# One-pass gelu, and work of each stage begun inside the stage ahead of it, in an encoder layer

### What is the reference?

```python
proj = rms_norm(x, g) @ w_in                 # 512 lru_x, 512 lru_g, 256 q_lat, 128 kv_lat, 32 k_rope
xc = depthwise_conv(lru_x, conv_w, conv_b)   # 4 taps
...                                          # for each direction:
r = sigmoid(xc @ w_a + b_a); i = sigmoid(xc @ w_x + b_x)
log_a = -8.0 * r * softplus(-lam)
u = sqrt(-expm1(2.0 * log_a)) * (i * xc)
h = scan(h * exp(log_a) + u)                 # both directions are added
y_lru = gelu(lru_g) * h_sum                  # jax.nn.gelu, tanh form
q = rms_norm(q_lat) @ w_uq; q_pe = rope(q[..., 64:])
kv = rms_norm(kv_lat) @ w_ukv; k_pe = rope(k_rope)
y_mla = softmax(q k^T / sqrt(96)) v          # 8 heads, 2048 x 2048 scores
h = x + concat(rms_norm(y_lru), rms_norm(y_mla)) @ w_o
u = depthwise_conv(rms_norm(h) @ w_up, ffn_conv_w, ffn_conv_b)   # 3 taps, 2 x 2816 columns
out = rms_norm(h + (silu(u[..., :2816]) * u[..., 2816:]) @ w_down)
```

### Which lines change?

Gelu becomes one ScalarE pass from PSUM to bf16, and the factor 2 that it lacked against the old form moves into the square root (scale -0.25 and bias 0.25 where -0.0625 and 0.0625 stood). q begins while the last group runs: its staging tiles lie elsewhere, three of its blocks stand ahead of `lru_out` on VectorE, V is taken out of the q blocks (half of it goes into the K loop), K's 32 tiles go round six banks, two of three evacuated by ScalarE, and the ones of VA are filled by GpSimd. In the token part the rope of k is done for two blocks at a time on GpSimd, and VectorE's order differs. Three of up's first tiles stand inside the last steps of the output projection, and the first two blocks of down no longer wait for up's last product.

```diff
@@ TensorE
+            def v_mm(s, v):
+                if v >= 2:
+                    e.wait_ge(*VAD.at(s, v - 2))
+                else:
+                    e.wait_ge(*TAN.at(s, 3, 1, 1, 0))
+                i = e.matmul(bank(4 + v % 2), ckvT[:, tk(v)], w_ukv_b[:, :, 64:128], start=True, stop=True)
+                i.then_inc(*VMM.tick(s, v))
...
+            def k_mm(s, u):
+                t, h = u // 8, u % 8
+                if u >= 6:
+                    if (u - 6) % 3 == 2:
+                        e.wait_ge(*KEV.at(s, u - 6))
+                    else:
+                        e.wait_ge(*KEA.at(s, u - 6))
+                elif u == 0:
+                    e.wait_ge(*QRP.at(s, NB - 1, 1))
+                elif u >= 4:
+                    e.wait_ge(*QTE.at(s, NB - 6 + u))
+                e.matmul(bank(KBANK[u % 6])[0:64, :], w_ukv_b[:, h, 0:64], ckvT[:, t * 512:(t + 1) * 512], start=True, stop=True).then_inc(*KMM.tick(s, u))
...
                 e.wait_ge(*GG.at(s, 3, 3))
-                e.wait_ge(*TAN.at(s, 3, 1, 1, 1))
                 q_head(s, 0)
                 for blk in range(NB):
                     if blk + 1 < NB:
                         q_head(s, blk + 1)
                     q_tail(s, blk)
-                e.wait_ge(*QTE.at(s, NB - 1))
+                    if blk >= 8:
+                        v_mm(s, blk - 8)
+                for u in range(32):
+                    k_mm(s, u)
+                    if u % 3 == 2 and u // 3 < 8:
+                        v_mm(s, 8 + u // 3)
+                e.wait_ge(*KEA.at(s, 31))
+                e.wait_ge(*KEV.at(s, 29))
                 e.wait_ge(*VAD.at(s, NB - 1))
...
+                e.wait_ge(*VONE.at(s))
                 e.wait_ge(*KPED.at(s, 7))
                 score(s, 0)
...
+                    if blk == NB:
+                        e.wait_ge(*WUP[0].at(s, 0, 1))
+                        e.wait_ge(*HNT.at(s, 11))
+                        up_tile(s, 0, 0, 2)
+                    if blk == NB + 1:
+                        e.wait_ge(*H1.at(s, NB - 1, 0))
+                        up_tile(s, 0, 0, 0)
+                        up_tile(s, 0, 0, 1)
                     if blk >= 2:
                         h_transpose(s, blk - 2)
...
-                e.wait_ge(*ACTD.at(s, NJ - 1))
                 e.wait_ge(*WDA.at(s, NJA - 1))
+                e.wait_ge(*UCB.at(s, NJ - 1, 0, 1))
+                e.wait_ge(*ACTD.at(s, NJA - 1))
                 for blk in range(4):
+                    if blk == 2:
+                        e.wait_ge(*ACTD.at(s, NJ - 1))
                     for n in range(2):
                         down_mm(s, blk, n, 0, NJA)
@@ ScalarE
-            def gelu_square(s, c, t):
+            def gelu(s, c, t):
                 e.wait_ge(*FG.at(s, c, t))
-                if c > 0:
-                    e.wait_ge(*GG.at(s, c - 1, t))
-                e.activation(out=gt[t][:, :], in_=bank(t), func=AF.Square).then_inc(*GSQ.tick(s, c, t))
-
-            def gelu_tanh(s, c, t):
-                e.wait_ge(*GPL.at(s, c, t))
-                e.activation(out=gt[t][:, :], in_=gt[t][:, :], func=AF.Tanh, scale=GC2 / 2).then_inc(*GSG.tick(s, c, t))
+                e.activation(out=yTl[:, c, t * 512:(t + 1) * 512], in_=bank(t), func=AF.Gelu_apprx_tanh).then_inc(*GG.tick(s, c, t))
...
                     lru_exp(s, c, 0, 0)
-                    gelu_square(s, c, 0)
-                    gelu_square(s, c, 1)
                     lru_exp(s, c, 0, 1)
-                    gelu_square(s, c, 2)
-                    gelu_square(s, c, 3)
                     for t in range(4):
-                        gelu_tanh(s, c, t)
+                        gelu(s, c, t)
                     lru_sqrt(s, c, 0)
@@ VectorE, token part
+                    if n >= 6 and n % 2 == 0:
+                        lat_evacuate(s, (n - 6) // 2)
+                    if n >= 4 and n % 2 == 0:
+                        lat_normalize(s, (n - 4) // 2)
                     if n + 4 < NB:
                         x_normalize(s, n + 4)
...
-                    if n >= 4 and n % 2 == 0:
-                        lat_normalize(s, (n - 4) // 2)
-                    if n >= 6 and n % 2 == 0:
-                        lat_evacuate(s, (n - 6) // 2)
@@ VectorE, groups (the eight calls of gelu_poly and gelu_out in a group are gone)
-                    lru_scan(s, c, 1)
+                    lru_scan(s, c, 1, 0)
+                    if c == 3:
+                        q_rope(s, 0)
+                    lru_scan(s, c, 1, 1)
...
+                        q_rope(s, 1)
+                        q_rope(s, 2)
                     lru_out(s, c)
-                e.wait_ge(*YL.at(s, 3))
-                e.memset(VA[:, :, 64:128], 1.0).then_inc(*VONE.tick(s))
...
+                for blk in range(3, NB):
+                    q_rope(s, blk)
+                    if blk >= 9:
+                        v_evacuate(s, blk - 9)
+                for v in range(7, NB):
+                    v_evacuate(s, v)
+                    u = 3 * (v - 8) + 2
+                    if v >= 8:
+                        k_evacuate(s, u)
+                k_evacuate(s, 26)
+                k_evacuate(s, 29)
@@ GpSimd
-                    rope_k(s, n)
+                    if n % 2 == 1:
+                        rope_k(s, n // 2)
...
                 for blk in range(NB):
                     rope_q(s, blk)
+                e.wait_ge(*SCN.at(s, 3, 1, 1))
+                e.memset(VA[:, :, 64:128], 1.0).then_inc(*VONE.tick(s))
                 load_w_o(s)
```

More of the change, by code:

```diff
@@ L123, in emit_program @@
     HT = T // 2
-    gt = [sb(f"gt{i}", R + (140288, 142336, 193024, 161792)[i], F32, [512]) for i in range(4)]
     xc = [sb(f"xc{i}", R + (24576, 16384)[i], F32, [T]) for i in range(2)]
@@ L135, in emit_program @@
     yTm = sb("yTm", R + 156672, BF16, [4, T])
-    qst = [sb(f"qst{i}", R + 173056 + 1536 * i, BF16, [8, 96]) for i in range(2)]
-    qt1 = [sb(f"qt1{i}", R + 176128 + 1024 * i, F32, [8, 32]) for i in range(2)]
-    qt2 = [sb(f"qt2{i}", R + 178176 + 1024 * i, F32, [8, 32]) for i in range(2)]
+    qst = [sb(f"qst{i}", R + 24576 + 1536 * i, BF16, [8, 96]) for i in range(2)]
+    qt1 = [sb(f"qt1{i}", R + 27648 + 1024 * i, F32, [8, 32]) for i in range(2)]
+    qt2 = [sb(f"qt2{i}", R + 29696 + 1024 * i, F32, [8, 32]) for i in range(2)]
     PT = [sb(f"PT{i}", R + 181248 + 3072 * i, BF16, [3, 512]) for i in range(3)]
@@ L216, in emit_program @@
     XTA = sig("xT_by_act")
-    GSQ = sig("gelu_square")
-    GPL = sig("gelu_poly")
-    GSG = sig("gelu_tanh")
     GG = sig("gg_done")
@@ L298, in slot_set @@
         return ((c * 2 + p) * 2 + i) % 4
+    KBANK = (0, 1, 2, 3, 6, 7)
     PAIRS = (((0, 0), (1, 1)), ((0, 1), (1, 0)))
@@ L421, in lat_transpose @@
                     e.wait_ge(*CLAT.at(s, n))
-                    e.wait_ge(*KST.at(s, n))
+                    e.wait_ge(*KST.at(s, q))
                     for c in range(3):
@@ L480, in q_tail @@
                     e.wait_ge(*QTE.at(s, blk - 2))
+                else:
+                    e.wait_ge(*TAN.at(s, 3, 1, 1, 1))
                 for h in range(8):
@@ L548, in h_transpose, with up_tile @@
                 i.then_inc(*HTP.tick(s, blk))
+            def up_tile(s, j, part, t):
+                if j > 0:
+                    if t == 0:
+                        e.wait_ge(*UCB.at(s, j - 1, part, 0))
+                    elif t == 1:
+                        e.wait_ge(*UCA.at(s, j - 1, part, 1))
+                    elif t == 2:
+                        e.wait_ge(*UCB.at(s, j - 1, part, 1))
+                for k in range(8):
+                    i = e.matmul(bank(part * 4 + t), wupb[j % 2][:, k, part * 128:(part + 1) * 128], hnT[:, k, t * 512:(t + 1) * 512], start=k == 0, stop=k == 7)
+                if t % 2:
+                    i.then_inc(*UPM.tick(s, j, part, t // 2))
             def up_mm(s, j):
@@ L553, in up_mm @@
                     for t in range(4):
[L554 to L564, removed]
+                        if j > 0 or part > 0 or t == 3:
+                            up_tile(s, j, part, t)
             def down_mm(s, blk, n, first, last):
@@ L665, in token_evacuate @@
                     e.wait_ge(*CLAT.at(s, n - 8))
-                    e.wait_ge(*RT1.at(s, n - 8, 1))
+                    e.wait_ge(*RT1.at(s, n // 2 - 4, 1))
                 e.copy(out=lat[n // 4 % 2][:, n % 4, :], in_=bank(6)[:, 0:416]).then_inc(*LAT.tick(s, n))
@@ L723, in lru_sqrt @@
                     e.wait_ge(*AEX.at(s, c, p, it, 1))
-                    e.activation(out=a2[k][:, :], in_=a2[k][:, :], func=AF.Sqrt, bias=QTR, scale=-0.0625).then_inc(*ASR.tick(s, c, p, it))
+                    e.activation(out=a2[k][:, :], in_=a2[k][:, :], func=AF.Sqrt, bias=QTR, scale=-0.25).then_inc(*ASR.tick(s, c, p, it))
             def q_nope(s, blk):
@@ L729, in q_nope @@
                     if blk == 0 and n == 0:
-                        e.wait_ge(*YL.at(s, 3))
+                        e.wait_ge(*IUX.at(s, 2, 1, 1))
```

(114 more changed lines are left out.)

### What did one profiled run look like?

How to read it: one execution, slowest core, us unless ns; L and a number is a source line. 1 busy time by engine, 2 the same in 40 slices (tenths; PEclk the granted TensorE clock), 3 DMA queues, 4 the chain that set the end, 5 groups by cost and what they waited for, 6 DMA issues and landing times.

```text
span 2205.9 us, 27211 instructions; the slowest of 8 cores (2199.5 to 2205.9 us)
## 1 busy us (share of the span) xinstructions
PE 1863.2 (84%) x9056; PEld 822.5 (37%) x9056; DVE 1478.5 (67%) x1379; ACT 1281.3 (58%) x1369; POOL 374.7 (17%) x636
## 2 busy tenths in 40 slices
PE   3665369999989999989976552799999899999998
PEld 1322133333444444434433221333334444444443
DVE  2779864555778899843346898555558699898222
ACT  3589659999445444421156985799984444444011
POOL 3600032000311111111054000400003111111100
PEclk8878689999999999999988776999999999999999
DMA  8300030000645544449341001200018355432632
GB/s 218 42 1 0 9 51 8 1 1 1 180 155 58 58 53 39 39 72 231 114 158 23 0 1 29 39 1 1 1 37 238 79 58 58 48 38 27 147 115 96
DMA packets 132888, 139.11 MB, mean 63 GB/s; under 512 B 95760, under 2 KB 102544, under 8 KB 132752
## 3 DMA queue, kind: packets, MB, share of 16 engines
q0 software_dynamic: 107648, 47.07, 18.2%
q1 hardware_dynamic: 25104, 90.31, 12.4%
HBM read 148.76 MB, written 33.55 MB: 83 GB/s over the span
## 4 chain that ended last, share of the span: by engine, by line
PE 44%; DVE 24%; issue 16%; ACT 11%; POOL 3%; DMA 2%; DVEq 1%; ACTq 0%; POOLq 0%
PE ps L569 14%; PE ps L501 11%; PE ps L513 10%; DVE acc L1030 8%; DVE acc L1026 8%; ACT acc L770 2%; ACT sgl L778 2%; DMA w_in_f<-w_in 2%; PE ps L443 2%; DVE h1t L1004 2%; PE ps L412 1%; PE ps L460 1%; PE ps L562 1%; PE ps L482 1%; PE ps L492 1%
## 5 line engine op out<-in xcount | busy, mean ns | idle before, releaser
L562 PE MATMUL ps<-hnT,wupb 128*128 128x512 bf16 x2816 | 611.2, 380 | 2.7 <-ACT hnT L761 2.7
L751 ACT ACTIVATE PT<-ps 128x1536 bf16<-128x1536 f32 x342 | 459.8, 1559 | 5.0 <-PE ps L501 4.8
L562 PEld LDWEIGHTS ps<-hnT,wupb 128*128 128x128 bf16 x2816 | 276.2, 98 | 337.3 <-issue 7.5
L770 ACT ACTIVATE acc<-ps,CST 128x1024 f32<-128x1024 f32 x176 | 211.2, 1200 | 279.1 <-PE ps L562 279.1
L986 DVE RECIPROCAL rden<-ps 64x512 f32<-64x512 f32 x64 | 215.0, 3359 | 213.5 <-PE ps L513 213.5
L501 PE MATMUL ps<-QT,KT 96*128 96x512 bf16 x1024 | 280.2, 382 | 8.0 <-ACT PT L751 4.0
L513 PE MATMUL ps<-PT,VA 128*128 128x512 bf16 x1024 | 279.6, 381 | 0.0
L1026 DVE SCALAR_TENSOR_TENSOR acc<-ps,CST,acc 128x1023 f32<-128x1023 f32 (+1 forms) x176 | 225.2, 1280 | 61.6 <-ACT acc L770 57.2
L1030 DVE SCALAR_TENSOR_TENSOR acc<-ps,CST,acc 128x1023 f32<-128x1023 f32 (+1 forms) x176 | 225.8, 1283 | 18.7 <-DVE acc L1026 0.5
L784 ACT ACTIVATE ysq<-yo 128x1024 bf16<-128x1024 f32 x32 | 33.8, 1057 | 287.0 <-DVE yo L1050 287.0
L569 PE MATMUL ps<-wdbA,actT 128*128 128x512 bf16 x704 | 164.5, 386 | 14.3 <-DVE actT L1039 14.3
(11 more groups left out here) (133 smaller groups left out, 2250.9 us busy)
## 6 DMA issues: line engine op xcount, KB each, us to landing
wupb<-w_up POOLq DMA_DIRECT2D x88, 256.0 KB, 5.5
xt<-x SPq DMA_DIRECT2D x32, 512.0 KB, 10.6
xr<-x SPq DMA_DIRECT2D x32, 512.0 KB, 6.1
out<-h1t SPq DMA_DIRECT2D x32, 512.0 KB, 3.8
hr<-out SPq DMA_DIRECT2D x32, 512.0 KB, 4.6
out<-yo SPq DMA_DIRECT2D x32, 512.0 KB, 2.9
wdbA<-w_down POOLq DMA_DIRECT2D x22, 256.0 KB, 6.9
wdbB<-w_down POOLq DMA_DIRECT2D x22, 256.0 KB, 14.5
```

What stands on the lines that cost most here:

```text
L562: i = e.matmul(bank(part * 4 + t), wupb[j % 2][:, k, part * 128:(part + 1) * 128], hnT[:, k, t * 512:(t + 1) * 512], start=k == 0, stop=k ...
L751: e.activation(out=PT[u % 3][:, 0:n, :], in_=PS[:, 3 * (u % 2):3 * (u % 2) + n, :], func=AF.Exp).then_inc(*EXPD.tick(s, u))
L770: i = e.activation(out=acc[part][:, hf * HT:(hf + 1) * HT].rearrange("p (a b) -> p a b", a=2), in_=PS[:, part * 4 + hf * 2:part * 4 + hf * ...
```

### What were the times without the change?

| what | us |
|---|---|
| median of 3 runs | 2209.29 (2208.72 to 2210.87) |
| the profiled execution | 2207.62 |
| its span, slowest core (core 5) | 2205.9 |
| busy: TensorE, VectorE, ScalarE, GpSimd | 1863.2, 1478.5, 1281.3, 374.7 |
| mean granted TensorE clock of that core | 0.929 |
| idle of TensorE ahead of the first down matmuls, released by the last product of up (L1039), both sequences | 14.3 |

### What did the forecast say?

VectorE was taken to set the pace up to attention, ScalarE close behind, with TensorE full in attention, up and down. Terms summed to 37 us per sequence, twice 74, or 2135 us; discounted to 2143 us, range 2112 to 2178.

### Faster or slower?

Faster: a run takes 2.6% less time than it did.

| | before | after |
|---|---|---|
| undisturbed runs, median (us) | 2209.3 | 2151.3 (2149.2 to 2151.8) |
| the profiled execution (us) | 2207.62 | 2151.78 |
| its span on the slowest core, core 5 in both (us) | 2205.9 | 2150.0 |
| busy TensorE, VectorE, ScalarE, GpSimd (us) | 1863.2, 1478.5, 1281.3, 374.7 | 1862.5, 1420.6, 1281.8, 386.1 |

The ratio is 0.9735, with a 95% interval from 0.9721 to 0.9748: 58 us less.

What follows compares the result with a forecast made beforehand.

Steps and rivals of the forecast that it cites:

- Gelu: LRU groups: 32 VectorE passes go, VectorE then waits for ScalarE's square root; of 21 us, 7 credited per sequence.
- token part: Start of each sequence: GpSimd has half as many rope operations, but no engine is full there; 3 us per sequence.
- discount: Whole kernel: overlaps seldom pay in full, as the next wait appears, so 2143 us was taken instead of 2135.
- seam to down: Between up and down: 44 matmuls not needing the last products cover 14.3 us of idle (both sequences); 7 us per sequence.
- The fill and the q stretch: From lru_out to attention: fill on GpSimd, early q blocks, half of V moved; attention begins about 16 us earlier per sequence.
- head start of three q blocks: Last LRU group: three q blocks ahead of lru_out leave about 13 at 2.1 us after it; within the 16 us.
- extra table loads: LRU groups: gelu probably needs a third table, one more load of 1.28 us per group; 10 us if on the path.
- strongest way to slower: Table loads on all groups' path, late VA fill holding up first scores, early tiles delaying last transposes: about 2218 us; slower 0.06.
- seam to up: Between output projection and up: three early up tiles fill 4 us of TensorE's idle per sequence.

### Why was the prediction nearly right, and where it was not?

Measured are 58 us less (2151.3 us); forecast were 66 (2143 us), a sum of 74 with a discount. The outcome has no single cause. The largest that was shown is VectorE's work taken off the way between the LRU groups and attention: with the fill of the ones in VA put back on VectorE the kernel takes 17.6 us more, with the old four-pass gelu put back 15.1 us more. Added up, as if they did not touch each other, the two are 33 of the 58 us; in the two traces the groups and the stretch of q, v and k account for 28.8 of the 55.9 us. The rest (12.5 us in the token part, 13.0 from K to the last up matmul) was read from the traces and by exclusion.

That the total came so near is in part luck. Per sequence, groups and q together gave 15.3 and 13.5 us where 23 were forecast, and the seam to down nearly nothing where 7 were; the token part and the stretch to the last up matmul gave 6.3 and 5.2 us more than forecast, and the discount of 8 us in all took up half of what was left.

- **The fill and the q stretch: right in mechanism, a little short.** The forecast gave 16 us per sequence to q, v and k, and the stretch got 13.6 and 13.8 us shorter. Its own terms (59.0 us behind `lru_out` before, 13 q blocks at 2.1 us and 13.5 us of K after) would have given 18. K took 13.7 us; the 13 blocks took 31.7 us, 2.4 each, as the 16 blocks had before. The fill is the bulk (8.8 us per sequence when put back). The head start of three q blocks, the other reason given, was mis-sized: moved behind `lru_out` they cost only 2.6 us per sequence, since ahead of it they make the last group 5 us longer. GpSimd has to combine each block's rope, and its two operations take 2.3 and 2.6 us while VectorE runs `lru_out`, against 0.46 us each otherwise, so the third block only got through when `lru_out` was done. The Trainium skill, page "GPSIMD Engine Reference", section "1. Specifications", says that GpSimd's SBUF interfaces are shared with VectorE, with contention when VectorE's instruction has two SBUF inputs. By that rule the trace agrees: the operations of 2.3 to 2.6 us fall together with the scan and `lru_out`, which read two SBUF tensors each. What the new order of V and the six banks of K are worth was not tried by itself.
- **Gelu: right in size, though the trace seems to say otherwise.** 7 us per sequence were credited of the 21 that VectorE loses, since VectorE would then wait for the square root. Between the two traces the groups got only 1.7 us shorter and 0.3 us longer; yet with the old gelu put back they are 6 us longer and the kernel 7.5 us per sequence slower. With the three q blocks taken out of the last group the groups are 153.3 and 154.0 us, against 160.4 and 158.8 before: the gain was there and had been filled. The wait that took the rest is the one named: 17.7 us ahead of VectorE's product with the square root, 2.6 us before. But the forecast counted this gain and the head start of q as if each had the room in the last group to itself.
- **The extra table loads: mostly hidden.** They were the first part of the strongest way to slower (10 us on the path). They exist (four of 1.28 us per sequence) but run for the most part while the gate matmuls are still on TensorE: with tanh in the place of gelu, which needs no load of its own there, the pass waits 4.9 instead of 0.5 us for TensorE, the groups are 0.9 and 2.7 us shorter on the mean of the cores, and the kernel takes 1.6 us less.
- **The seam to down: wrong, and the step that failed.** The forecast took the 14.3 us of TensorE's idle ahead of down as gain, 7 us per sequence. The early matmuls do fill it, but the second half of the first four blocks needs weights that are loaded only after up's last matmul, into the tile that held up's input. The last packet of that transfer ended 25.6 and 23.5 us after this matmul in the two sequences, while the early half was through in 19.0; TensorE then waited 7.0 and 4.9 us. Before, the wait for the last product hid the transfer to its end: the packets ended at 25.5 and 25.2 us, the first half was through at 28.3 and 28.7, and TensorE did not wait for the weights. So the second half now begins only 2.2 and 4.6 us earlier than before, and 2.5 us go again, since its 88 matmuls take 21.7 and 21.8 us instead of 19.2: behind the wait, in which TensorE stood idle, the granted clock is 0.88 instead of 1.00, and in the first sequence the first 12 of them took 0.43 us each, the others 0.22 (the levels of 1.2 and 2.4 GHz). (Before, the first half paid this behind the old wait, with 21.5 and 21.2 us.) On the slowest core the whole stretch changed by +0.4 and -1.9 us, and with the old wait put back the kernel takes 2150.9 us, the same. So the term is about 0 to 2 us instead of 7 per sequence.
- **The seam to up: right in mechanism, a little small.** The forecast was 4 us per sequence, from three early tiles that run where TensorE stood idle. From the last matmul of the output projection to the last one of up each sequence took 309.1 instead of 314.2 us, 5.1 less; the tiles' 24 matmuls of 0.22 us are 5.2. The granted clock in that stretch is 1.00 instead of 0.83 (the full 2.4 GHz instead of a mean between 1.2 and 2.4), which had not been counted: the first eight matmuls of up took 0.43 us each before and 0.22 after, 1.7 us in all. This was read from the traces alone. The other 2.8 us that the first sequence gained from K to the last up matmul lie in attention and the projection, and no run asked for their cause.
- **The token part: twice the 3 us forecast** (5.4 and 7.2). Putting VectorE's old order back costs 1.5 us in all, so what remains is GpSimd's shorter list of rope operations; that was not tried by itself, and the cause stays open to that extent.

The fill on GpSimd did not hold up the first scores, the second part of the way to slower: it takes 6.92 us there, from 294.9 to 301.8 us, inside the K loop that ends at 310.4. The early tiles did delay the last transposes, the third part: these end 8.9 us behind the projection's last matmul instead of 7.2, which the 5.1 us gained at the seam to up already contain.

### What carries over to other kernels?

An idle time names the wait that ended last, not the only one: before counting it as gain, look for the transfer that was also under way and would have ended it a little later, and for where its issue is held. What a freed engine is worth is asked by putting the work back, not by comparing the stretch in two traces, when the same change has filled the room with something else. And when work is moved beside a neighbour, look at the duration of the same instruction with and without that neighbour running.

### What did the runs show of the hardware?

- A GpSimd operation of 128x128 elements took 0.46 us, and 2.3 to 2.6 us when it fell together with VectorE passes of 2.3 us over two SBUF tensors; it ended about 0.3 us after such a pass.
- Filling 128x8192 bf16 elements takes 6.92 us on GpSimd, right behind the operation ahead of it. On VectorE the row of the fill has 6.88 us, and 8.5 us pass from the end of the pass ahead to its end. So GpSimd needs no longer for it.
- After TensorE's waits of 5 to 7.5 us at the seam to down (before, after, and with the old wait put back) the next 88 matmuls took 20.8 to 21.8 us instead of 19.2, at a granted clock of 0.88 to 0.92 instead of 1.00: such a wait cost about 2 us more than its length, ahead of down as well as within it.
- A load of an activation table took 1.28 us, and the next activation started within 0.02 us of its end (191 to 200 us of the kernel after).
